# Attention mask products on halves of the TensorE array, turns ordered in twos, and mixer weights cast in DRAM early

**Profile.** One profiled execution on the slowest core, in us unless ns is written; L12 is line 12 of the kernel. 1 busy time (PEld: TensorE's weight loads), 2 busy tenths in 40 slices (PEclk: granted clock), 3 DMA queues, 4 the chain that ended last, 5 costly groups with the idle time before them and its releaser, 6 DMA issues. The chain is left out here.

```text
span 2941.4 us, 64940 instructions; the slowest of 8 cores (2922.7 to 2941.4 us)
## 1 busy us (share of the span) xinstructions
PE 2343.5 (80%) x23997; PEld 1378.6 (47%) x24304; DVE 1778.9 (60%) x2150; ACT 1697.4 (58%) x2357; POOL 820.5 (28%) x1326
## 2 busy tenths in 40 slices
PE   2699994888855678888888877878775569999999
PEld 1455552667751233333334444434443346666666
DVE  0166665234444899999999999879896322222221
ACT  3467763234346788889898878878775322222211
POOL 0167765234464221210102111021132112222222
PEclk9799996898987899999999999999998689999999
DMA  6667633011011222222223334354458621111110
GB/s 217 185 188 202 195 116 102 30 45 37 18 36 36 71 67 95 93 93 102 102 98 117 118 124 140 134 145 131 153 165 183 156 59 42 37 37 37 37 37 23
DMA packets 93957, 294.31 MB, mean 100 GB/s; under 512 B 11344, under 2 KB 23632, under 8 KB 91472
## 3 DMA queue, kind: packets, MB, share of 16 engines
q1 hardware_dynamic: 82576, 262.87, 25.9%
q0 software_dynamic: 11072, 27.27, 5.7%
HBM read 283.67 MB, written 33.69 MB: 108 GB/s over the span
## 5 line engine op out<-in xcount | busy, mean ns | idle before, releaser
L1406 DVE TENSOR_SCALAR_CACHE_REDUCE junk<-score,thr 128x512 uint8<-128x512 f32 (+15 forms) x194 | 912.5, 4703 | 28.9 <-POOL thr L1329 4.6
L1301 ACT ACTIVATE E<-pp 128x1024 bf16<-128x1024 f32 x544 | 557.7, 1027 | 265.2 <-PE pp L1218 252.0
L1299 ACT ACTIVATE E<-pp 128x1024 bf16<-128x1024 f32 x544 | 545.1, 1031 | 19.1 <-PE pp L1202 18.9
L1211 PE MATMUL pp<-qT,KT 64*128 64x128 bf16 x2176 | 218.6, 222 | 173.9 <-DMA KT<-KT_scr 80.8
L1236 PE MATMUL pp<-E,dgw 128*128 128x512 bf16 x1008 | 325.1, 399 | 16.0 <-issue 9.9
L1211 PEld LDWEIGHTS pp<-qT,KT 64*128 64x128 bf16 x2176 | 131.7, 96 | 325.3 <-issue 318.0
L1248 PEld LDWEIGHTS pp<-V,E 128*128 128x128 bf16 x4352 | 197.7, 100 | 157.5 <-issue 81.8
L1558 PE MATMUL pp<-x1T,score 128*128 128x128 bf16 x4096 | 238.6, 221 | 34.5 <-ACT rr L1597 34.5
L1337 POOL TENSOR_SCALAR sst<-sst 128x2 f32<-128x2 f32 x15 | 10.7, 711 | 897.2 <-ACT sjunk L1279 897.2
L1201 PE MATMUL pp<-IKT,iqT 64*128 64x512 bf16 x544 | 213.3, 392 | 53.5 <-ACT E L1299 26.3
L1558 PEld LDWEIGHTS pp<-x1T,score 128*128 128x128 bf16 x4096 | 235.1, 99 | 40.4 <-issue 36.7
(11 more groups left out here) (232 smaller groups left out, 4067.1 us busy)
## 6 DMA issues: line engine op xcount, KB each, us to landing
V<-V_scr SPq DMA_DIRECT2D x136, 520.0 KB, 4.8
KT<-KT_scr SPq DMA_DIRECT2D x136, 512.0 KB, 3.7
xt<-xb SPq DMA_DIRECT2D x64, 512.0 KB, 5.5
stw<-w_in SPq DMA_DIRECT2D x8, 1572.0 KB, 8.1
V_scr<-Vg SPq DMA_DIRECT2D x16, 520.0 KB, 3.0
wa<-w_ada SPq DMA_DIRECT2D x2, 4096.0 KB, 28.1
wab<-w_ada POOLq DMA_DIRECT2D x4, 2048.0 KB, 23.5
KT_scr<-KTg SPq DMA_DIRECT2D x16, 512.0 KB, 3.1
```

What stands on the lines that cost most here:

```text
L1211: pe.matmul(bank[:, j * 128:(j + 1) * 128], lhsT=kt_t[0:64, j, kt * 128:(kt + 1) * 128], rhs=q_t[0:64, j, :], start=(j == 0), stop=False, ...
L1299: act.activation(out=E[t % NE][:], in_=TP[t % 2][:], func=AF.Relu).then_inc(a_ev, 1)
L1301: act.activation(out=E[t % NE][:], in_=TP[t % 2][:], func=AF.Exp, scale=0.125).then_inc(a_ev, 1)
L1406: dve.tensor_scalar(out=junk8[:, 0:nk], in0=sc[:, 0:nk], scalar1=t[:, k:k + 1], scalar2=0.0, op0=OP.is_ge, op1=OP.add, accum_out=ct[:, k:k ...
```

**Old kernel.**

| | value |
|---|---|
| median of 3 runs | 2957.19 us (2954.8 to 2990.4) |
| the profiled execution's own time | 2942.94 us |
| its span, slowest core | 2941.4 us (cores 2922.7 to 2941.4) |
| mean granted TensorE clock, slowest core | 0.926 |
| busy: PE, DVE, ACT, POOL | 2343.5, 1778.9, 1697.4, 820.5 us |

**Reference program.**

```python
def dsa_sparse_attention(q, k, v, iq, ik, iw):
    # q, k, v: (B,S,H,dh); iq: (B,S,Hi,di); ik: (B,S,di); iw: (B,S,Hi)
    top_k = min(TOPK_MAX, S // 4)                      # 256
    key_chunk = jnp.arange(S) // CHUNK                 # chunks of 64
    def block(i):                                      # 128 queries
        ...
        admissible = key_chunk[None, :] <= q_chunk[:, None]
        rel = jax.nn.relu(jnp.einsum('bthd,bsd->bths', iq_b, ik_f) * (IDX_DIM ** -0.5))
        score = jnp.einsum('bths,bth->bts', rel, iw_b)
        score = jnp.where(admissible[None], score, -jnp.inf)
        _, idx = lax.top_k(score, top_k)
        ...
        logits = jnp.einsum('bthd,btkhd->bthk', q_b, k_sel).astype(jnp.float32) * (dh ** -0.5)
        logits = jnp.where(valid[:, :, None, :], logits, -jnp.inf)
        p = jax.nn.softmax(logits, axis=-1).astype(v.dtype)
        return jnp.einsum('bthk,btkhd->bthd', p, v_sel)

# one layer, x (2, 8192, 1024), 8 heads of 64, 8 index heads of 64
h = rms_norm(x, g_norm1[l]) * (1.0 + sc1) + sh1
u = h @ w_in[l]
q, k, v, iq, ik, iw, ca, cg = jnp.split(u, split_pts, axis=-1)
...
attn = dsa_sparse_attention(q, k, v, iq, ik, iw)
conv = conformer_conv(ca, cg, w_dw[l], b_dw[l], g_conv_ln[l], b_conv_ln[l])
mixed = jnp.concatenate([rms_norm(attn, g_out_attn[l]), rms_norm(conv, g_out_conv[l])], axis=-1)
x = x + gt1 * (mixed @ w_out[l])
h2 = rms_norm(x, g_norm2[l]) * (1.0 + sc2) + sh2
f = jnp.square(jax.nn.relu(h2 @ w_ff1[l])) @ w_ff2[l]
x = x + gt2 * f
```

**Change tried.**

- The two mask products of an a turn (128 rows of the array, 512 columns each) become four, of 64 rows and 256 columns each: rows 0 to 63 hold queries 0 to 63 and only add to their columns. They go in two pairs, each with one product on either half of the array and one in either PSUM bank. Between the pairs, half of the products of turn t (its consume) are issued, and TensorE waits for the first pair by a semaphore.
- In every turn the first half of the consume now stands inside the fill of turn t + 2, and the second behind it.
- The sorting keys of the turns are made equal for turns 2m and 2m + 1 of a kind, so that turns of a kind go in twos.
- 24 casting transfers, three at the end of each of the steps 0 to 7, write the mixer's weights as bfloat16 into DRAM. The loads of the last steps read these and wait until all 24 are done.
- `FILL_FIRST` was True before; its other branch goes. The search is the same.

```diff
--- before.py
+++ after.py
...
@@ -96,6 +95,9 @@
     V_scr = scr("V_scr", [NG, 128, 4, 520])
     qT_scr = scr("qT_scr", [NSLOT, 128, 4, 128])
     iqT_scr = scr("iqT_scr", [NSLOT, 128, 4, 128])
+    wo_scr = scr("wo_scr", [D, D])
+    w1_scr = scr("w1_scr", [D, 4 * D])
+    w2_scr = scr("w2_scr", [4 * D, D])
     mix_scr = scr("mix_scr", [NSLOT, 128, 8, 128])
 
     pe, act, dve, pool, sp = nc.tensor, nc.scalar, nc.vector, nc.gpsimd, nc.sync
...
@@ -1038,6 +1041,7 @@
         a_asq = sem("attention_squares")
         a_rs = sem("attention_rstd_steps")
         a_ga = sem("attention_gain_loaded")
+        w_cast = sem("mixer_weights_cast")
         w_ldo = sem("w_out_loaded")
         w_ld1 = sem("w_ff1_loaded")
         w_ld2 = sem("w_ff2_loaded")
@@ -1067,15 +1071,16 @@
             return lo, math.exp(-lo * lo / 2) / math.sqrt(2 * math.pi) / p / math.log(2.0)
 
 
+
         turns = []
         step_of = []
         for s in range(NSLOT + 3):
             mine = []
             if s < NSLOT:
-                mine += [((0.0 if i < Z_LEAD else Z_END * i / (4 * ngs[s])), 0, "z", s, i) for i in range(4 * ngs[s])]
+                mine += [((0.0 if i < Z_LEAD else Z_END * (i - i % 2) / (4 * ngs[s])), 0, "z", s, i) for i in range(4 * ngs[s])]
             if 0 <= s - 2 < NSLOT:
                 na = 4 * ngs[s - 2]
-                mine += [(A_BEG + (1 - A_BEG) * (i + 0.5) / na, 1, "a", s - 2, i) for i in range(na)]
+                mine += [(A_BEG + (1 - A_BEG) * (i - i % 2 + 1) / na, 1, "a", s - 2, i) for i in range(na)]
             if 0 <= s - 3 < NSLOT:
                 mine += [(0.6, 2, "x", s - 3, 0)]
             for key in sorted(mine):
@@ -1124,8 +1129,17 @@
             Wok += [pen16[b][:, :], dgw[b][:].rearrange("p h t -> p (h t)")]
             Wo_free += [("search", NSLOT - 2 + b), ("z", NSLOT - 2 + b)]
 
+        casts = [(w_out, wo_scr, k) for k in range(8)] + [(w_ff1, w1_scr, k) for k in range(8)] + [(w_ff2, w2_scr, k) for k in range(0, 32, 4)]
+
+        def pool_casts(s):
+
+            for src, dst, k in casts[3 * s:3 * s + 3]:
+                rows = slice(k * 128, (k + (4 if src is w_ff2 else 1)) * 128)
+                pool.dma_start(out=dst[rows, :], in_=src[rows, :]).then_inc(w_cast, 16)
+
         def wait_place(what):
             kind, n = what
+            w_pool.wait_ge(w_cast, 16 * len(casts))
             if kind == "z":
                 w_pool.wait_ge(a_con, con_of(last_z(n)))
             elif kind == "search":
@@ -1138,15 +1152,15 @@
             for k in range(8):
                 if free_step(Wo_free[k]) == s:
                     wait_place(Wo_free[k])
-                    pool.dma_start(out=Wok[k], in_=w_out[k * 128:(k + 1) * 128, :]).then_inc(w_ldo, 16)
+                    pool.dma_start(out=Wok[k], in_=wo_scr[k * 128:(k + 1) * 128, :]).then_inc(w_ldo, 16)
             for k in range(8):
                 if free_step(W1_free[k]) == s:
                     wait_place(W1_free[k])
-                    pool.dma_start(out=W1k[k], in_=w_ff1[k * 128:(k + 1) * 128, :]).then_inc(w_ld1, 16)
+                    pool.dma_start(out=W1k[k], in_=w1_scr[k * 128:(k + 1) * 128, :]).then_inc(w_ld1, 16)
             for f in range(32):
                 if free_step(W2_free[f]) == s:
                     wait_place(W2_free[f])
-                    pool.dma_start(out=W2f[f], in_=w_ff2[f * 128:(f + 1) * 128, :]).then_inc(w_ld2, 16)
+                    pool.dma_start(out=W2f[f], in_=w2_scr[f * 128:(f + 1) * 128, :]).then_inc(w_ld2, 16)
 
         def kv_load(k):
             n_, g_ = glist[k]
@@ -1190,7 +1204,10 @@
             else:
                 w_pe.wait_ge(a_scA, k + 1 - n_)
 
-        def pe_fill(t):
+        a_before = [sum(kind == "a" for kind, _, _ in turns[:t]) for t in range(NTURN)]
+
+        def pe_fill(t, mid):
+
             kind, n, i = turns[t]
             w_pe.wait_ge(a_ev, t - 1)
             bank = TP[t % 2]
@@ -1214,27 +1231,42 @@
                               rhs=q_t[64:128, j, :], start=(j == 0), stop=False, skip_group_check=True)
                 w_pe.wait_ge(a_R4, 4)
                 w_pe.wait_ge(a_m, n + 1)
-                pe.matmul(bank[:, 0:512], lhsT=m_t[:, c0:c0 + 128], rhs=R4[:], start=False, stop=True, skip_group_check=True)
-                pe.matmul(bank[:, 512:1024], lhsT=m_t[:, c0:c0 + 128], rhs=R4[:], start=False, stop=True, skip_group_check=True).then_inc(a_fill, 1)
+
+                def half_mask(lo, par):
+                    return pe.matmul(bank[:, par * 512:(par + 1) * 512].rearrange("p (j t) -> p j t", j=4)[:, :, lo:lo + 64],
+                                     lhsT=m_t[lo:lo + 64, c0:c0 + 128], rhs=R4[lo:lo + 64, :].rearrange("p (j t) -> p j t", j=4)[:, :, lo:lo + 64],
+                                     start=False, stop=True, skip_group_check=True)
+
+
+
+                half_mask(0, 0).then_inc(a_hm, 1)
+                half_mask(64, 1).then_inc(a_hm, 1)
+                mid()
+                w_pe.wait_ge(a_hm, 2 * a_before[t] + 2)
+                half_mask(64, 0)
+                half_mask(0, 1).then_inc(a_fill, 1)
+                return
             else:
                 w_pe.wait_ge(a_rs, 4 * (n + 1))
                 for pr in range(4):
                     last = pe.transpose(PPh[2 * (t % 2)][:, pr * 128:(pr + 1) * 128], ab[n % 2][:, pr * 128:(pr + 1) * 128], ident_b[:])
                 last.then_inc(a_fill, 1)
-
-        def pe_consume(t):
+            mid()
+
+        def pe_consume(t, part):
+
             kind, n, i = turns[t]
             if kind == "z":
                 g, j = i // 4, i % 4
                 sb_ = 2 + (gbase[n] + g) % 2
-                if j == 0:
+                if j == 0 and part == 0:
                     wait_score_bank(gbase[n] + g - 2)
                 w_pe.wait_ge(a_dgw, 8 * (n + 1))
                 w_pe.wait_ge(a_ev, t + 1)
-                for e in range(2):
-                    h = 2 * j + e
-                    last = pe.matmul(PB[sb_], lhsT=dgw[n % 2][:, h, :], rhs=E[t % NE][:, e * 512:(e + 1) * 512], start=(h == 0), stop=(h == 7))
-                last.then_inc(a_con, 1)
+                h = 2 * j + part
+                last = pe.matmul(PB[sb_], lhsT=dgw[n % 2][:, h, :], rhs=E[t % NE][:, part * 512:(part + 1) * 512], start=(h == 0), stop=(h == 7))
+                if part == 1:
+                    last.then_inc(a_con, 1)
             elif kind == "a":
                 g, kt = i // 4, i % 4
                 k = gbase[n] + g
@@ -1242,26 +1274,26 @@
                 w_pe.wait_ge(a_fin, 4 * n)
                 w_pe.wait_ge(a_ev, t + 1)
                 for par in range(2):
-                    for j in range(4):
+                    for j in range(4) if par == part else ():
                         h = 2 * j + par
                         po, hc = 6 + h // 4, (h % 4) * 65
                         last = pe.matmul(PB[po][:, hc:hc + 65], lhsT=E[t % NE][:, par * 512 + j * 128:par * 512 + (j + 1) * 128],
                                          rhs=V3[k % 2][:, kt, h * 65:(h + 1) * 65],
                                          start=(i == 0 and h % 4 == 0), stop=(i == 4 * ngs[n] - 1 and h % 4 == 3), skip_group_check=True)
-                last.then_inc(a_con, 1)
+                if part == 1:
+                    last.then_inc(a_con, 1)
 
         def att_pe():
-            pe_fill(0)
-            pe_fill(1)
+            pe_fill(0, lambda: None)
+            pe_fill(1, lambda: None)
             for t in range(NTURN):
-                ahead = t + 2 < NTURN - 1
-                if ahead and FILL_FIRST:
-                    pe_fill(t + 2)
-                if t == NTURN - 1:
-                    pe_fill(t)
-                pe_consume(t)
-                if ahead and not FILL_FIRST:
-                    pe_fill(t + 2)
+                if t + 2 < NTURN - 1:
+                    pe_fill(t + 2, lambda: pe_consume(t, 0))
+                else:
+                    if t == NTURN - 1:
+                        pe_fill(t, lambda: None)
+                    pe_consume(t, 0)
+                pe_consume(t, 1)
 
 
         def act_copy_scores(n, g):
@@ -1380,6 +1412,7 @@
                     pool_final(s - 3)
                 if s < NSLOT:
                     pool_first(s)
+                pool_casts(s)
                 if s < NSLOT + 2:
                     pool_weights(s)
```

More of the change, by code:

```diff
@@ L28 @@
 A_BEG = 0.05
-FILL_FIRST = True
 _SLOT_NG = [1, 3, 5, 7, 9, 11, 13, 15, 16, 14, 12, 10, 8, 6, 4, 2]
@@ L1029, in build_nc @@
         a_con = sem("turn_consumed")
+        a_hm = sem("half_masks_added")
         a_scA = sem("scores_copied")
```

**Estimate beforehand.** Attention was taken as bound by TensorE's turns with ScalarE until VectorE's search limits, capping gains near 66 us. Turns 40 plus casts 25 gave 65 us, taken as 50 for imperfect overlap: 2957 - 50 = 2907 us, range 2868 to 2968.

**Effect.** Slower: a run takes 1.8% more time than it did.

The changed kernel takes 3010.78 us (median of 4 runs, 2998.28 to 3014.23); the kernel before, with one run more of its own beside these, 2973.8 us (2954.8 to 3012.64). The ratio is 1.0178, with a 95% interval of 1.0128 to 1.0228: slower by 1.8%. The ratio compares undisturbed executions alone and leaves out slower ones of the kernel before, that of 3012.64 us among them, so it is not the quotient of the two medians. The forecast was 2907 us, with a range that ended at 2968.

A forecast was written before the change was run, and what follows sets the result against it.

The forecast's parts named there:

- The quieter steps carry the cast: Attention steps before the late weight loads: the forecast took them to carry the early casts, with no cost put against it.
- early casts shrink the late waits by a third: Between 1700 and 2350 us, TensorE's 70.6 us of key waits were to lose a third, 25 us, as late loads halve.
- the half products save 0.2 us of streaming: Attention turns: mask products in two pairs stream in 0.22 us instead of 0.44; 0.08 us won in each of 544 turns.
- turns in twos count for nothing: Order of the attention stage's turns: putting pairs of a kind together was to move turns little, counted as 0.
- VectorE's waits cap the gain at 66 us: Attention from 1700 us: VectorE waits some 95 us, 25.4 us behind the last search; about 66 us winnable before search limits.
- The way to the other side: Each attention turn: TensorE's wait costs 0.2 us beyond the halves' saving; 65 us slower, 3022 us; over 2% slower: 0.08.

**Why the prediction was wrong.**

**The main cause.** The kernel became slower because the 24 casting transfers were issued three at once behind each of eight attention steps, and each burst of the large ones (1 MB written apiece) held up the loads of the keys for the next step, from DRAM into two buffers: a load that lands in 3.7 us as a rule took up to 31.4 us, and TensorE stood still for 9 to 28 us at a time, 85.3 us before 1700 us on the slowest core where it had been 10.1 us. With the casts alone, and the matrix products as before, the kernel was 1.14% slower than before (1.0073 to 1.0154); with the same bytes in the same stage in pieces of 0.25 MB, spread over the steps, it was 0.89% faster (0.9872 to 0.9949), and TensorE's waits for keys before 1700 us fell from a mean of 80.5 us to 13.5 us. The pieces were smaller and also kept clear of the start of a step, where both key buffers are refilled; which of the two did it, no run parted.

**"The quieter steps carry the cast": the step that failed.** The forecast took the steps before 1700 us, with a DMA share of 0.16 to 0.34, as able to carry the casts, and priced this at nothing. With the copies made in these steps and never read, the kernel was 2.29% slower (1.0194 to 1.0263), with 82.6 us of waits for keys there in place of 11.9. A mean share over 200 us says nothing of a burst: around the second of the five large bursts, 1127 to 1146 us, the DMA share was 0.94 and TensorE did 0.89 us of work in 19.4 us. Columns: stretch, length, busy time of PE, PEld, DVE, ACT and POOL, granted clock, DMA share, GB/s.

```profile
1127.00:1146.40 19.40, 0.89 (x4) 0.17 (x5) 18.28 (x16) 2.14 (x3) 0.00 (x0) 0.61 0.94 172
1146.40:1149.00 2.60, 2.57 (x23) 1.20 (x24) 2.60 (x1) 0.77 (x1) 0.00 (x0) 0.50 1.02 419
1149.00:1152.00 3.00, 3.00 (x22) 1.02 (x18) 2.66 (x5) 2.36 (x5) 1.83 (x3) 0.54 0.07 26
1152.00:1156.00 4.00, 3.87 (x48) 1.85 (x46) 3.90 (x3) 3.29 (x4) 1.73 (x2) 1.00 0.00 0
```

TensorE ran out of work 2.6 to 4.9 us after the first of the held-up loads was issued; that, and not the mean share, was the room there was. The Trainium skill says in "DMA: Bandwidth & Descriptors", section "Queues, rings and completion order", that each DMA engine takes turns between the queues that have work, a packet at a time. The trace agrees: between 1127 and 1143 us the casts' queue had 96 packets and the queue with the keys 94. But the former carried 2.10 MB and the latter 0.10 MB, as a packet of a cast had 32 KB and took some 3.7 us, while those taken in turn with it had 1 KB. They were of a load of queries and a store, 128 KB each, that stood in the queue ahead of the keys; the keys themselves landed 1.6 to 2.8 us behind the last cast in each of the five bursts. So turns by packet shared the engines' time 25 to 1 against the small packets. Beside pieces of 0.25 MB, whose packets had 16 KB, a key load took 4.6 us at the median and 8.6 at most. Whether the keys would have come in time without the small packets ahead of them, no run shows.

**The stall also costs clock.** The rows above show TensorE's granted clock at 0.50, its lower level of 1.2 GHz, when work resumed after the 18.5 us wait; it stayed at 0.50 to 0.54 for 5.6 us, and was at 1.00, 2.4 GHz, from 1152 us. The forecast had no such term. In the kernel before it was at 0.50 too behind the longest wait for keys, of 15.5 us (2236 to 2240 us), so this is a part of the price of a long wait, not a thing of this change.

**That early casts shrink the late waits by a third: right.** TensorE's waits for keys from 1700 us on fell from a mean of 69.6 us to 49.6 us with the casts alone, 29%, and to 36.6 us with all of the change. In time, reading the copies late was worth somewhat more than the 25 us put for it: against a kernel that makes the copies and doesn't read them, it gives 2.29 - 1.14 = 1.15%, some 34 us.

**That the half products save 0.2 us of streaming, and with it 0.08 us of each attention turn, 40 us in all: wrong in size and sign.** An attention turn is the work on 128 keys and 8 heads: logits, mask, exp by ScalarE, then the product with V, called the consume. Without the casts, with all of the change to the turns, the kernel was 0.42% slower (1.0027 to 1.0058), and 0.35% (1.0006 to 1.0064) with the half products and the split consume but the old order of the turns. The halves of a pair do start together, as forecast, but a pair of 256 columns keeps the next product off for 0.22 us, not 0.11. The starts of the products in the traces show why. Where a product on halves follows one on halves, or a full one a full one, only columns count: two full mask products of 512 columns start 0.22 us apart, and pairs of logit products of 128 columns on halves 0.05 us (1900.73 to 1900.78 us), with the mask pair 0.06 us behind the last (1900.84). Where the kind changes, 0.1 us more passes: an index pair of 512 columns on halves holds the next full product off for 0.32 us (1899.71 to 1900.03 us), and before the change the first full mask product came 0.15 us behind the last logit pair (1902.66 to 1902.81 us). Before, a turn changed kind twice: from the logits to the masks, and from the consume to the next fill. The new one changes four times, as half of a consume on the whole array stands between the two pairs. Two changes more are 0.2 us, about the 0.22 us that the columns save. The Trainium skill, in "TensorEngine Tiling (Array Packing)", section "Key Properties", says that a change of the tiling mode drains the array; the 0.32 us beside the 0.22 us agree with it, here with about 0.1 us a change.

The 0.35% that comes on top fits with the evacuation: ScalarE starts 0.98 us behind the first mask product where the product between the pairs is one of 512 columns (1900.84 to 1901.82), where it started 0.75 us behind (1902.81 to 1903.56). The first product now starts 0.11 us sooner, as no change of kind stands before it, which leaves about 0.12 us. ScalarE's waits for mask products between 1100 and 1700 us grew from a mean of 64.0 us to 70.6 us with the half products and the split consume alone. That this is all of the 0.35% was argued from these rows, not shown: no run split the consume without the halves.

**That turns in twos count for nothing: right as far as can be told.** The ratio to the kernel before was 1.0042 with turns of a kind in twos and 1.0035 without, with intervals that overlap.

**That VectorE's waits cap the gain at 66 us: never tested, and no guard below.** The sum was off by a little: 63.9 + 31.5 us of waits, less the single one of 25.4 us, are 70 us. Nothing came near this cap. VectorE waited for scores 21.1 us before 1700 us, and 77.8 us with the change, so the long stops of TensorE went through to it. The best kernel, with the casts in pieces and the turns as before, gained 0.89%, some 26 us, about half of the 50 us forecast; its attention is 1366 us, 27 us under before, and VectorE's early waits are back at 21.2 us.

**The way to the other side.** As its rival the forecast named the wait of TensorE on itself inside each turn, at 65 us. The waits of a mask product for a mask product come to 2 us in all on the slowest core from 900 to 2420 us. That side of the change did cost 0.4%, some 12 us; most of the 1.8% came from the part that had been booked as a gain, the casts, 1.14% alone. The two together make 1.56%, inside the interval of the whole change.

**What to carry to other kernels.**

Background transfers are judged by the longest time that they keep a double-buffered load from landing, not by the mean DMA share of the stage. Here the same bytes, cut into pieces and tied to the progress of the work, went from a 1.1% loss to a 0.9% gain. Before full products are split onto halves of the array, count how often the kind changes in one round of the loop: at 0.1 us each, two changes ate the 0.22 us that was to be saved. And a part of a change that is meant to take traffic away in one place must be looked at where it adds traffic.

**What was not expected of the hardware.**

- A 512 KB load beside three casting transfers from DRAM to DRAM took up to 31.4 us. In one such burst the DMA engines were busy at a share of 0.94 but moved only 172 GB/s; just behind it, they moved 419 GB/s at 1.02. So a high share with a low rate marks these casts. Their packets of 32 KB took some 3.7 us each, and for each packet of theirs the other queue got one through, of 1 KB.
- In the projection stage, with little other traffic, the same casts issued one by one still moved the first mask from 924 to 957 us in the mean; ScalarE waited 23.8 to 30.2 us there for its own small stores.
- A change between products on halves and on the whole array costs about 0.1 us (0.32 us in place of 0.22 us for 512 columns).
